# A norm's root moved behind the modulation's sums, and two weight splits moved beside it

**Profiler page.** The page is one execution under the profiler, slowest core; times in us unless marked ns, Lnnn a source line. Parts: engine busy times, 40 slices in busy tenths (PEclk is TensorE's granted clock), DMA queues, the critical chain, the costliest instruction groups (busy, mean ns, idle before and its releaser), DMA issues.

```text
span 3165.4 us, 38541 instructions
## 1 busy us (share of the span) xinstructions
PE 2895.0 (91%) x13692; PEld 2407.7 (76%) x13692; DVE 2151.4 (68%) x3418; ACT 997.2 (32%) x1284; POOL 165.5 (5%) x147
## 2 busy tenths in 40 slices
PE   3966788999999999899999999499999987999997
PEld 2653456899999999889999998288886763588885
DVE  5457747987788882466556655878887556387886
ACT  3211434333344433333333333222223236232222
POOL 0000100000111110010100010000000000100000
PEclk7986899999999999999999999799999999899998
DMA  5225001244677775677777774023332210122231
GB/s 204 87 78 191 30 27 69 91 168 167 225 270 272 269 269 194 208 264 256 263 263 252 253 261 161 14 87 99 99 99 84 83 54 1 47 80 89 97 99 53
DMA packets 148933, 465.12 MB, mean 147 GB/s; under 512 B 9712, under 2 KB 83824, under 8 KB 116848
## 3 DMA queue, kind: packets, MB, share of 16 engines
q1 hardware_dynamic: 117888, 335.01, 31.0%
q0 software_dynamic: 18432, 67.12, 6.1%
q10 hardware_dynamic: 12528, 61.87, 4.8%
HBM read 403.14 MB, written 60.82 MB: 147 GB/s over the span
## 4 chain that ended last, share of the span: by engine, by line
PE 87%; DVE 8%; ACT 2%; DMA 1%; issue 1%; POOL 0%; SPq 0%; ACTq 0%; DVEq 0%
PE ps L343 25%; PE ps L347 25%; PE ps L346 25%; PE ps L1876 3%; PE ps L1627 2%; PE ps L2058 1%; DVE sb_stats L1551 1%; DMA sb_stage<-w_ada_l 1%; DVE sb_ada_sum L1055 1%; PE ps L1810 1%; PE ps L1644 1%; DMA sb_xT<-x_l 1%; PE ps L1844 0%; PE ps L2085 0%; PE ps L1949 0%
## 5 line engine op out<-in xcount | busy, mean ns | idle before, releaser
L343 PE MATMUL ps<-sb_hL,sb_wH 128*128 128x512 f32 (+1 forms) x2256 | 877.4, 389 | 75.5 <-DVE sb_hL L1405 32.6
L313 DVE TENSOR_TENSOR sb_wL<-sb_stage,sb_wH 128x2048 fp32r<-128x2048 f32 (+2 forms) x257 | 539.4, 2100 | 479.7 <-ACT sb_wH L308 479.1
L347 PE MATMUL ps<-sb_hH,sb_wH 128*128 128x512 f32 (+1 forms) x2256 | 857.9, 380 | 0.0
L346 PE MATMUL ps<-sb_hH,sb_wL 128*128 128x512 f32 (+1 forms) x2256 | 857.4, 380 | 0.0
L308 ACT ACTIVATE sb_wH<-sb_stage 128x2048 fp32r<-128x2048 f32 (+2 forms) x257 | 447.1, 1757 | 330.7 <-PE ps L343 272.6
L343 PEld LDWEIGHTS ps<-sb_hL,sb_wH 128*128 128x128 f32 x2256 | 426.0, 189 | 152.5 <-issue 70.7
L346 PEld LDWEIGHTS ps<-sb_hH,sb_wL 128*128 128x128 f32 x2256 | 426.4, 189 | 67.9 <-issue 5.8
L347 PEld LDWEIGHTS ps<-sb_hH,sb_wH 128*128 128x128 f32 x2256 | 425.6, 189 | 66.5
L343 PE MATMUL ps<-sb_waL,sb_wH 128*128 128x448 f32 x1024 | 372.7, 364 | 13.9 <-issue 13.9
L347 PE MATMUL ps<-sb_waH,sb_wH 128*128 128x448 f32 x1024 | 371.8, 363 | 0.0
L346 PE MATMUL ps<-sb_waH,sb_wL 128*128 128x448 f32 x1024 | 369.4, 361 | 0.0
(11 more groups left out here) (334 smaller groups left out, 3290.1 us busy)
## 6 DMA issues: line engine op xcount, KB each, us to landing
sb_stage<-u_l SPq DMA_DIRECT2D x64, 1024.0 KB, 4.8
sb_stage<-v_l SPq DMA_DIRECT2D x64, 1024.0 KB, 9.0
sb_stage<-up_l SPq DMA_DIRECT2D x44, 1024.0 KB, 6.1
g_scratch<-sb_ga ACTq DMA_DIRECT2D x64, 448.0 KB, 4.5
w_scratch<-sb_wst ACTq DMA_DIRECT2D x14, 2048.0 KB, 8.7
sb_wg<-w_scratch SPq DMA_DIRECT2D x32, 896.0 KB, 6.7
sb_scr<-g_scratch SPq DMA_DIRECT2D x64, 448.0 KB
sb_stage<-down_l SPq DMA_DIRECT2D x44, 512.0 KB, 3.4
```

The costliest lines, as they stand in the source:

```text
L313: dve.tensor_tensor(wL[k % SLOTS][:, 0:n], stage[k % STAGES][:, 0:n], wH[k % SLOTS][:, 0:n], ALU.subtract).then_inc(w_split, 1)
L343: m = pe.matmul(dst, lh, rl, start=first, stop=False)
L346: pe.matmul(dst, ll, rh, start=False, stop=False)
L347: return pe.matmul(dst, lh, rh, start=False, stop=last)
```

**Timings so far.**

| what | value |
|---|---|
| median of 3 runs | 3169.75 us (3168.92 to 3169.84) |
| profiled execution | 3167.25 us, span 3165.4 us |
| busy share: PE, DVE, ACT | 91%, 68%, 32% |
| chain that ended last: PE, DVE, ACT | 87%, 8%, 2% |
| 53 to 70 us: PE, DVE, ACT busy | 0.11, 13.17, 15.22 us of 17.00 |
| 84 to 106 us: PE busy, granted clock | 21.75 us of 22.00, 1.00 |

**Task.**

```python
mod = jax.nn.silu(c) @ w_ada[l] + b_ada[l]
sh1, sc1, gt1, sh2, sc2, gt2 = [m[:, None, :] for m in jnp.split(mod, 6, axis=-1)]

h = rms_norm(x, g_norm1[l]) * (1.0 + sc1) + sh1
proj = h @ w_in[l]
q_lat, kv_lat, k_rope, rq, rk, rv, rg = jnp.split(proj, offs, axis=-1)
...
```

**Modification.** VectorE takes the norm's root after all eight weighted sums, not after six, and then splits weight chunk 0 before it adds the modulation. ScalarE makes the high halves of chunks 0 and 1 right after the root's Sqrt, ahead of its wait for the modulation. The low half of chunk 1 stays behind the norm.

```diff
@@ ScalarE
             def norm(name, src, nkt, gains=None, shifts=None, dstH=None, dstL=None, ready=None, mod_at=None,
-                     late=None, pairs=False):
+                     late=None, pairs=False, beside=()):
...
                 act.activation(scr[:, 3, :], scr[:, 4, :], ACT.Sqrt).then_inc(s["root"], 1)
+                for c in beside:
+                    split_hi_at(act, c)
                 if mod_at:
                     act.wait_ge(s_ada["mod"], mod_at)
...
             norm("norm1", lambda k: xT[:, k, :], KT, lambda k: gain1[:, k:k + 1], lambda k: mod[:, k:k + 1],
-                 dstH=hH, dstL=hL, mod_at=2)
-            split_hi_at(act, 0)
-            split_hi_at(act, 1)
+                 dstH=hH, dstL=hL, mod_at=2, beside=(0, 1))
@@ VectorE
             for k in range(KT):
-                if k == KT - 2:
-                    norm_root("norm1", KT)
                 dve.wait_ge(ld_ada[k % 4], 16 * (k // 4 + 1))
...
                 dve.wait_ge(s_ada["summed"], k + 1)
+            norm_root("norm1", KT)
+            split_lo_at(dve, 0)
             dve.wait_ge(s_ada["cols"], 1)
...
             norm("norm1", lambda k: xT[:, k, :], KT, dstL=hL, dstH=hH, rooted=True)
-            split_lo_at(dve, 0)
             split_lo_at(dve, 1)
```

**Forecast.** The prediction took one chain through VectorE, ScalarE and TensorE as the bound: 3169.75 us, less 10.7 for the earlier copy, plus 1.4 for the clock, gives 3160.4 us, range 3157.5 to 3164.0.

**After the run.** About level: a run takes 0.31% less time than it did.

The kernel after the change takes 3158.99 us (median of 8 runs), the kernel before beside it 3169.80 us (8 runs). The ratio is 0.9969 with a 95% interval of 0.9959 to 0.9979: faster by 10.8 us by the medians, by 6.7 to 13.0 us by the interval. The profiled execution after took 3159.09 us with a span of 3157.3 us, against a span of 3165.4 us before: 8.1 us less.

A forecast was written before the change was run, and what follows sets the result against it.

The forecast's parts named there:

- The early steps: Around the norm: sums end about 36.3 us, root 43.3, modulation 45.6 instead of 53.22, last split near 61.1, copy about 72.8.
- TensorE's column sums: Ahead of the modulation: they take 7 us and end near 43.3 us, hidden behind the root.
- what the half clock gives back: At ScalarE's first latent copy: TensorE waits some 7 us, its clock falls, and 1.4 us go back.
- The sum: Whole kernel: 3169.75 us less 10.7 for the earlier copy plus 1.4 given back makes 3160.4 us.
- The feared way to end slower: Behind 84 us: thin products beside the norm leave 22 us of products at half clock, about 3181 us; slower 0.04.

**Why the prediction was right, and where a term was mis-sized.**

**The main cause** is the move of the norm's root. Before, VectorE took 6.95 us for the root between the sixth and the seventh weighted sum, and later idled 7.15 us while TensorE added up the columns of the finished sum. With the root behind all eight sums the two run side by side. With that move alone, and every split where it was, the kernel took 3157.61 us against 3168.72 (ratio 0.9961, 0.9947 to 0.9975), the modulation came 9.94 us earlier, and 9.93 us of that were left at the swap product. (The swap product is the first TensorE product that swaps the halves of a head for the rotary embedding; it serves here as the marker behind the changed stretch, 106.50 us in the kernel before and 98.03 after the change.) With the splits alone moved, it took 3167.60 us against the same 3168.72 (0.9986 to 1.0005), no difference that shows.

**The early steps held.** Predicted and measured after the change: the sums end at 36.3 (36.25); the root ends at 43.3 (43.23); the modulation comes at 45.6 (45.44); the one split left behind the norm ends near 61.1 (60.74); ScalarE's first copy of the latent product, which came at 83.54 before, comes near 72.8 (72.35). TensorE's column sums were put at 7 us and took 5.46, which moved nothing, as the root ended later.

**The term that was mis-sized** is what the half clock gives back. That TensorE would wait some 7 us for the copy and come out of it at half clock held: the wait was 7.79 us and the granted clock 0.50. The prediction took off 1.4 us, a little below the 1.7 us that the kernel before lost at its own start at half clock (a mean of 0.88 over 14 us). Measured were 2.72 us: from the copy to the swap product 25.68 us instead of 22.96. The half clock lasted from 73.07 to about 79.0 us, 5.9 us; in the kernel before, whose products started at 70.08, it was over at about 73.4 us:

```profile
70.00:73.40 3.40, 3.32 (x8) 2.67 (x9) 3.29 (x5) 0.55 (x1) 0.00 (x0) 0.50 0.71 214
73.40:74.00 0.60, 0.60 (x4) 0.49 (x3) 0.57 (x2) 0.00 (x0) 0.00 (x0) 0.97 0.94 396
```

With the wait filled by products that nobody reads, the clock stayed at 1.00 and the swap product came 2.94 us earlier, with the same loads landing. Why the half clock lasted longer here than at the start of before stays open.

**The sum** came out well for two misses that partly cancel: the copy moved 11.19 us rather than 10.7, and 2.72 us went back rather than 1.4, which leaves 8.47 where 9.3 was predicted. The span of the profiled execution fell by 8.1 us; the medians of 8 runs differ by 10.8 us, with an interval of 6.7 to 13.0 that holds both. The predicted 3160.4 us stands against 3158.99. That the median lies below the forecast, while the traces gained less than forecast, is within the scatter of the executions (3156.34 to 3162.93 us after the change) and no merit of the sum. The feared way to end slower, the clock at half through all the products that follow, did not come: the clock was 1.00 from 80 us on.

**What the splits are worth** beside the root, the prediction did not say. Alone, the low half of the first chunk falls into VectorE's idle ahead of the modulation and costs nothing there. Beside the moved root that idle is gone: TensorE's column sums end at 41.76, the root at 43.23, and the split of 2.29 us then delays the modulation (45.44 instead of 43.28 with the root alone). All that it saves is the 1.11 us in which VectorE waited for ScalarE's first split, and little more: the copy comes 1.25 us earlier (72.35 against 73.60). For that the first products start at 49.07 instead of 60.14 us, end early, and TensorE waits and loses its clock, 2.72 us. So at the swap product the splits on top of the root have taken 1.46 us away (98.03 against 96.57). Not all of that lasts: at the first product of the later query projection it is 0.58 us (318.84 against 318.26), and by the spans 0.5 us (3157.3 against 3156.8). About 0.45 us of it is evened out at TensorE's next start at half clock, where the kernel with the root alone stayed at half clock for longer (a mean of 0.73 against 0.78 over 10 us). The times, 0.9969 (0.9959 to 0.9979) with both parts and 0.9961 (0.9947 to 0.9975) with the root alone, are too close to tell the two apart.

**What to carry to other kernels.**

When two pieces of work are to be moved into an idle stretch, ask how long the stretch is: here 7.15 us of VectorE's idle took one root of 6.95 us, and the split that was sent to the same place only lay in front of the modulation instead of behind the norm. Starting TensorE earlier is worth nothing if its next wait ends where it did: products that began 11 us earlier made a wait of 7.79 us out of one of 0.9 us, and the clock fell to half in it. A gain is best followed from marker to marker down the chain (modulation, copy, swap product), since then what is given back shows up between two of them. It pays to set one marker well behind the next start at half clock too: of the 1.46 us between two of these kernels at the swap product, 0.58 us were left at 318 us.

**What the runs showed of the hardware.**

Two equal waits of TensorE, 7.79 us each, were followed by half-clock stretches of different length: from 73.07 to about 79.0 us after the whole change, from 81.28 to about 84.5 us with the splits alone, and they cost 2.72 and 1.54 us. So the price of one start at half clock, taken from a single trace, can be off by a factor of nearly two. At the next such start, with the same work behind it, the mean clock over the first 10 us was 0.80 before, 0.78 after, 0.73 with the root alone, 0.85 with the splits alone and 0.76 with the wait filled. In both waits of 7.79 us the granted clock was still 1.00 in the first part of the wait (65 to 68 us after the change) and 0.50 by its end.

The column sums, the same 32 instructions, took 6.99 us before, after 12 us of idle, at a clock of 0.50. After the change they began at 36.30 us, behind an idle of 2.62 us, and the clock fell while they ran:

```profile
36.30:38.00 1.70, 1.70 (x15) 1.70 (x16) 1.67 (x2) 0.00 (x0) 0.00 (x0) 1.00 0.17 72
38.00:41.80 3.80, 3.77 (x19) 3.68 (x18) 3.07 (x3) 1.41 (x2) 0.00 (x0) 0.50 0.00 0
```

They took 5.46 us there. In the run with the filled wait they took 4.38 us, behind 2.16 us of idle, with the clock at 1.00 from 36.1 to about 39.0 us and at 0.50 behind that; with the root alone moved they took 5.94 us, behind 1.31 us of idle, with the clock at 1.00 until about 37.5 us. TensorE showed as busy without a gap while the clock fell. The idle just before does not order the three: the shortest idle had the longest sums.
